# The combination of an expert block is put off by one block, between the up and the down products

### Which function is being tuned?

```python
def expert_block(args):
    xb, e = args
    hdn = jax.nn.silu(xb @ w_eg[e]) * (xb @ w_eu[e])
    return hdn @ w_ed[e]
...
y_sorted = out.reshape(n_blocks * MOE_ROW_BLOCK, d)[dest]
y_slots = jnp.zeros((m, d), y_sorted.dtype).at[order].set(y_sorted).reshape(n, k, d)
return jnp.einsum('nkd,nk->nd', y_slots, combine.astype(y_slots.dtype))
```

### What was edited?

TensorE does `up`, `combine` of the block before last, `down` of the last block, `turn`, where it did `up`, `down`, `turn`, `combine` of the last block. The first combination of a layer adds zeros, for which VectorE clears comb; the counts of `comb_ready` and `y_kept` are one higher for each layer. The release of the ring's slots (`w_free`) stands after the turn.

```diff
--- before.py
+++ after.py
@@ -1089,8 +1089,8 @@
 
                 def combine(n, last_one=False):
 
-                    pe.wait_ge(y_kept, n + 1)
-                    pe.wait_ge(comb_ready, n + 1)
+                    pe.wait_ge(y_kept, n + l + 1)
+                    pe.wait_ge(comb_ready, n + l + 1)
                     for i in range(2):
                         for c in range(4):
                             mm(zbanks[c][:, i * NP:(i + 1) * NP], yb[32 * c:32 * c + 32, i * 128:(i + 1) * 128],
@@ -1130,12 +1130,6 @@
                         last = mm(pgut[:, i * BLK:(i + 1) * BLK], gu[:, i * 128:(i + 1) * 128], fold[:, :], start=True, stop=True)
                     last.then_inc(gut_done, 1)
 
-                def turn_and_combine(n):
-
-                    turn(n)
-                    combine(n)
-                    pe.reg_add(seen, seen, 1)
-
                 def look_ahead(next_blocks):
 
                     pe.reg_mov(blocks, blocks_ahead)
@@ -1148,13 +1142,14 @@
                     more = look_ahead(next_blocks)
                     clear()
                     turn(pe.snap(seen, min_val=0, max_val=200))
-                    pe.sem_inc(combined, 1)
                     pe.reg_add(seen, seen, 1)
                     with pe.If(more > 1):
                         with pe.Fori(1, more) as b:
                             n = up(0)
+                            combine(n)
                             down(n, 0)
-                            turn_and_combine(n)
+                            turn(n)
+                            pe.reg_add(seen, seen, 1)
                     pe.wait_ge(gu_done, pe.snap(seen, min_val=0, max_val=200) + 1)
                     pe.sem_inc(w_free, 2)
 
@@ -1163,16 +1158,21 @@
                     hold(pe, seen)
                     n = up(e, rounds)
                     more = look_ahead(next_blocks)
+                    combine(n)
                     down(n, e - 1, rounds)
                     with pe.If(more > 1):
                         with pe.Fori(1, more) as b:
-                            turn_and_combine(pe.snap(seen, min_val=0, max_val=200))
-                            down(up(e, rounds), e, rounds)
+                            turn(pe.snap(seen, min_val=0, max_val=200))
+                            pe.reg_add(seen, seen, 1)
+                            n = up(e, rounds)
+                            combine(n)
+                            down(n, e, rounds)
+                    turn(pe.snap(seen, min_val=0, max_val=200))
                     held = [j for j in range(3 * e - 1, 3 * e + 2) if j not in APART]
                     if held:
                         pe.wait_ge(y_done, pe.snap(seen, min_val=1, max_val=200))
                         pe.sem_inc(w_free, len(held))
-                    turn_and_combine(pe.snap(seen, min_val=0, max_val=200))
+                    pe.reg_add(seen, seen, 1)
 
                 ahead = pe.value_load(table[0:1, 1, 0:1], min_val=1, max_val=MAXBLK)
                 pe.reg_mov(blocks_ahead, ahead)
@@ -1186,10 +1186,11 @@
                     for j in range(ROUND):
                         expert(TAIL + j, table[0:1, 1, bass.ds(er * ROUND + TAIL + j + 1, 1)], er)
                 total = pe.snap(seen, min_val=1, max_val=200)
+                combine(total)
                 down(total, N_EXP - 1)
                 pe.wait_ge(y_done, total)
                 pe.sem_inc(w_free, 1)
-                combine(total, True)
+                combine(pe.snap(total + 1, min_val=1, max_val=201), True)
 
                 pe.wait_ge(zs_kept, l + 1)
                 for i in range(2):
@@ -1760,13 +1761,15 @@
 
                 d.wait_ge(rows_spread, (l + 1) * (16 * 2))
                 banks.wait_full(d, l, f"x{KD - 1}.1")
+                V.memset(comb, 0.0).then_inc(comb_ready, 1)
+                d.sem_inc(y_kept, 1)
                 hold(d, seen)
                 with d.Fori(0, N_EXP) as e:
                     nblk = d.value_load(table[0:1, 1, bass.ds(e, 1)], min_val=1, max_val=MAXBLK)
                     with d.Fori(0, nblk) as b:
                         n = d.snap(seen, min_val=0, max_val=200)
                         at = d.snap(e * MAXBLK + b, min_val=0, max_val=N_EXP * MAXBLK - 1)
-                        d.wait_ge(comb_ready, n + 1)
+                        d.wait_ge(comb_ready, n + l + 2)
                         for i in range(2):
                             V.scalar_tensor_tensor(hit[i], drow[2 + i], slot[:, bass.ds(at, 1)], drow[i],
                                                    ALU.is_equal, ALU.mult).then_inc(hits, 1)
```

### What does the profiler show before the change?

One profiled execution on the slowest core, in us unless ns is written; L12 is line 12 of the kernel. 1 busy time (PEld: TensorE's weight loads), 2 busy tenths in 40 slices (PEclk: granted clock), 3 DMA queues, 4 the chain that ended last, 5 costly groups with the idle time before them and its releaser, 6 DMA issues.

```text
span 1044.8 us, 22182 instructions
## 1 busy us (share of the span) xinstructions
PE 951.1 (91%) x7692; PEld 593.5 (57%) x7693; DVE 378.5 (36%) x1073; ACT 293.0 (28%) x683; POOL 71.9 (7%) x146
## 2 busy tenths in 40 slices
PE   5899999999999987889999999998999899788996
PEld 2567777467855443434556776755786545344443
DVE  2227732223261332223343484132326133232334
ACT  2334664410032111101144466552013211111112
POOL 1112000000100000000002110000010000000000
PEclk9899999999999999989999999999999999999998
DMA  9996323899387999999989333179952499999992
GB/s 365 321 388 239 121 87 117 345 421 420 128 321 290 422 422 422 421 395 410 422 300 421 128 120 121 61 274 421 421 230 111 147 417 422 422 421 408 404 422 105
DMA packets 66445, 320.02 MB, mean 306 GB/s; under 512 B 6170, under 2 KB 28130, under 8 KB 29378
## 3 DMA queue, kind: packets, MB, share of 16 engines
q1 hardware_dynamic: 63552, 314.86, 75.4%
q10 hardware_dynamic: 2690, 3.70, 1.1%
q0 software_dynamic: 128, 0.40, 0.1%
HBM read 316.42 MB, written 2.52 MB: 305 GB/s over the span
## 4 chain that ended last, share of the span: by engine, by line
PE 68%; DMA 17%; DVE 5%; ACT 5%; issue 3%; SPq 1%; POOLq 0%; POOL 0%; ACTq 0%; DVEq 0%; PEldq 0%
PE ps L618 21%; DMA ring<-wstream 17%; PE ps L1121 8%; PE ps L704 8%; PE ps L1096 5%; PE ps L1109 4%; PE ps L1130 4%; PE ps L1033 3%; PE ps L1099 3%; PE ps L772 1%; ACT work L1340 1%; PE ps L656 1%; DVE work L1536 1%; DVE top L1535 1%; PE ps L938 1%
## 5 line engine op out<-in xcount | busy, mean ns | idle before, releaser
L618 PE MATMUL ps<-h,ring 128*128 128x288 f32 x512 | 131.2, 409 | 1.0 <-ACT work L1257 1.0
L1121 PE MATMUL ps<-ring,h 128*32 128x512 f32 x896 | 114.0, 617 | 18.9 <-DMA ring<-wstream 15.9
L618 PE MATMUL ps<-work,ring 128*128 128x288 f32 x512 | 128.2, 409 | 0.0
L618 PEld LDWEIGHTS ps<-h,ring 128*128 128x128 f32 x512 | 94.9, 190 | 29.1 <-issue 4.4
L618 PEld LDWEIGHTS ps<-work,ring 128*128 128x128 f32 x512 | 96.0, 190 | 25.4
L704 PE MATMUL ps<-h,ring 128*128 128x288 f32 x416 | 105.1, 412 | 1.9 <-DVE h L1505 1.9
L1412 ACT ACTIVATE mraw<-ps 128x512 f32<-128x512 f32 x64 | 38.2, 597 | 239.7 <-PE ps L1121 239.3
L1771 DVE SCALAR_TENSOR_TENSOR h<-pads,rms,h 128x288 f32<-128x288 f32 x128 | 60.7, 516 | 93.2 <-issue 93.2
L704 PEld LDWEIGHTS ps<-h,ring 128*128 128x128 f32 x416 | 79.3, 192 | 26.4 <-issue 4.5
L1130 PEld LDWEIGHTS ps<-fold,mraw 128*128 128x128 f32 x512 | 62.1, 191 | 52.1 <-ACT mraw L1412 47.7
L1130 PE MATMUL ps<-fold,mraw 128*128 128x32 f32 x512 | 69.0, 278 | 21.7 <-PE ps L1109 18.3
(11 more groups left out here) (249 smaller groups left out, 970.2 us busy)
## 6 DMA issues: line engine op xcount, KB each, us to landing
ring<-wstream SPq DMA_DIRECT2D x272, 1024.0 KB, 15.9
work<-wstream SPq DMA_DIRECT2D x16, 1024.0 KB, 20.9
work<-pages SPq DMA_DIRECT2D x32, 192.0 KB, 3.2
work<-pages SPq DMA_DIRECT2D x32, 128.0 KB, 2.2
x<-x_in SPq DMA_DIRECT2D x1, 1152.0 KB, 5.3
out_y<-h ACTq DMA_DIRECT2D x4, 288.0 KB, 2.1
cs<-consts SPq DMA_DIRECT2D x1, 834.0 KB, 26.4
h<-rows_of_tokens ACTq DMA_DIRECT2D x2, 288.0 KB, 3.2
```

What stands on the lines that cost most here:

```text
L618: last = mm(out, w[:, (k0 + k) * stride:(k0 + k) * stride + 128], rhs(k), start=(k == 0), stop=(k == n - 1))
L1121: last = mm(pgu[32 * c:32 * c + 32, :], xs[:, k, :], w[:, c * 512:(c + 1) * 512], start=(k < 4), stop=(k >= 4), skip_group_check=True)
```

### What were the times without the change?

| | before |
|---|---|
| median of 3 runs | 1046.73 us (1043.97 to 1053.59) |
| profiled execution | 1046.63 us, span 1044.8 us |
| PE busy | 951.1 us, 91% |
| DVE busy | 378.5 us, 36% |
| ACT busy | 293.0 us, 28% |
| weights by the queue of SyncE | 314.86 MB, 75.4% of 16 DMA engines' span |
| chain that ended last | PE 68%, DMA 17%, DVE 5%, ACT 5%, issue 3% |

### What did the forecast say?

TensorE's blocks and, through late ring slots, the weight transfers were taken to bound the kernel. Layer 0 at -1.5 us and layer 1 at +4.6 us summed to about +3 us: 1049.5 us, 1041 to 1057 in 8 of 10 cases.

### Faster or slower?

New time over old: 1.006, so slower.

The changed kernel takes 1056.51 us (1053.44 to 1063.84, 8 runs), the kernel before in the same comparison 1048.62 us. The ratio is 1.006, with a 95% interval of 1.0035 to 1.0085: slower by 0.6%, 6.3 us.

A forecast was written before the change was run, and what follows sets the result against it.

The forecast's parts named there:

- A block falls by 0.28 us: Expert block: with the combination behind the up product, TensorE's 0.28 us wait for ScalarE's copy of the sums is hidden.
- The release comes 2.7 us later: Ring slots: a combination (1.64 us) and a turn (1.07 us) now precede the release; where transfers lack slots, later ones slip 2.7 us.
- Layer 0: 15 blocks are TensorE's own and give back 4.2 us, net -1.5 us: Layer 0: transfers start 2.7 us late; 15 blocks from the transfer landing at 427 us give back 0.28 us each.
- Layer 1: +3.2 us at the last transfer and +1.4 us behind it: End of layer 1: late slots delay the last transfer 3.2 us; one combination more, less the wait, adds 1.4; net +4.6 us.
- second late release: Layer 1, after about 8 TensorE-bound blocks give back 2.2 us: queue lacks slots again, release 2.7 us later, +3.2 at last transfer.
- The strongest way to the other side: All 64 blocks: enough queued transfers make late releases free, saving 18 us, ending near 1029 us; faster by over 1%: 0.08.

### Why was the prediction right in its range and half the size?

The changed kernel is 0.6% slower (1056.51 us against 1048.62 us), where +3 us, no change that counts, and a range of 1041 to 1057 us were forecast. **The main cause: the weight transfers bound both layers. The change releases the ring's slots 1.8 us later in a block, and the transfers lose time in gaps, so that TensorE gets the last weights of a layer 2 to 4 us later; and it moves one combination of 1.65 us behind them, so that 1.5 to 1.8 us more follow.** In two profiles the two loops grew by 8.5 and 9.3 us: 5.3 and 6.1 us of it ahead of the last weights, 3.2 us behind them. By the ratios of the runs it is 6.3 and 7.4 us. That the time fell into the range, 0.5 us inside its end, is in part luck: layer 0 went the other way than forecast, and layer 1 came near its forecast by another route.

- *A block falls by 0.28 us, since the copy of the gate and up sums is hidden.* Right in size: 5.75 to 5.50 us. Only a part of that wait was the copy, as with the release moved elsewhere and the copy where it was it fell to 0.12 us. The gain never reached the end, because it lies between transfers that are waited for.
- *The release comes 2.7 us later.* Right in kind, too large: SyncE went on 2.9 us into a block before and 4.7 us after. Only the combination counts; the turn was placed ahead of the release too, but the release passes once the down product is done. That late release costs by itself is shown with the order of before. With only the release moved by 1.1 us the loops took 2.1 us more each, where two profiles of one loop differed by 0.6 us (the time alone leaves it open: 1.0021, interval 0.9997 to 1.0046). With it moved behind the next up product for three experts of four they took 5.7 and 5.0 us more (1.0099, interval 1.006 to 1.0138).
- *Layer 0: 15 blocks are TensorE's own and give back 4.2 us, net -1.5 us.* This is the step that failed. Layer 0 took 5.0 us more (5.7 in the second profile). In the kernel before its loop did end on TensorE, but the last up weights had landed only 0.9 us ahead of their product; released 1.1 us later the transfers already bound the end. In the changed kernel they lost 4.2 us more in gaps, 2.4 us at the start of the loop and 1.8 us behind its middle, and landed 4.1 us later. The blocks before the end saved time only until they ran into them, 202.1 us after the loop's start in place of 198.8. And with layer 0 ending on a transfer, it too had the combination behind it, 11.0 us in place of 9.2, which the prediction had counted for layer 1 alone.
- *Layer 1: +3.2 us at the last transfer and +1.4 us behind it.* Near in size: +2.0 and +1.5 us, 3.5 us in place of 4.6. The first term came by another route than forecast: against before the transfers lost 0.9 us at the start of the loop and 3.3 us from 22 to 60 us, behind stalls of TensorE, and won back 1.5 us from 120 to 160 us, where the prediction had its second late release. With the combination ahead of the last up product, 9.3 and 9.1 us follow in the two layers as before; the median was 1055.34 us in place of 1057.48, with intervals that overlap.
- *The strongest way to the other side: the late releases cost nothing and 64 blocks keep 0.28 us, 1029 us.* It didn't come. With half of layer 1's expert bytes left out of both kernels, so that no transfer was waited for, layer 1's loop took 195.0 us with the changed order and 188.3 us with that of before (one execution each): even there the saving of 0.25 us for a block was outweighed.

That last pair shows a cost which the prediction lacked: stalls of TensorE's issue of up to 3.7 us in the blocks of experts 3 to 5, with a low granted clock behind them. In the kernel with all its bytes they are there too (blocks of 11.1, 9.0 and 7.1 us), and its transfers ran at 384 GB/s from 22 to 60 us of layer 1's loop (396 in the second profile), where the kernel before, and that kernel with the release alone moved by 1.1 us, moved 421. So the 2.0 us in layer 1 are not the late release alone, and how they divide between release and stalls stays open. In layer 0 the slow first block of the changed kernel (7.1 us in place of 5.8) explains little: in a profile where the order of before had one of 7.4 us, the last weights were taken up 0.4 us later and the loop was 0.6 us longer. A kernel that keeps the early release and the hidden copy was tried in two forms. Both brought waits of their own (0.4 us for the release's guard in each block), and in both TensorE took up layer 0's last weights as late as in the changed kernel or later (206.7 and 202.9 us after the loop's start, 202.1 there), so whether the order could pay with an early release was not shown.

On the transfers, the Trainium skill, DMA: Bandwidth & Descriptors, section "Where 436 GB/s comes from", puts the ceiling of the path into SBUF at 435 GB/s. By that the transfers could hardly run faster than the 422 GB/s of these traces; the trace agrees, as no stretch of 8 us of the two kernels' loops is above 426 GB/s. The same section has transfers from HBM bound lower, at about 358 GB/s; these, with one core at work, were faster, and the measurement decides. Only gaps could make them later.

### What carries over to other kernels?

Before a wait of the busiest engine is hidden, ask how far the transfers are behind it: when the two bounds are 1 us apart, as in layer 0 here, a saving on the one shows little, and a release of buffers that slips with the reordering shows at every place where the transfers lack slots. Keep the release of a slot right behind the last product that reads it, and don't let work that could be done while the last transfer is waited for move behind it. A stage that an average share calls compute bound (PE 91%) can end on its transfers.

### What did the runs show of the hardware that was not expected?

- A release that stands behind the turn's products in the program takes effect while they run: in a block of the changed kernel the turn runs from 4.5 to 5.6 us, and SyncE went on at 4.7 us. Behind turn and combination together (2.7 us of products) it moved by 1.1 us. An increment by the sequencer marks where the issue has got to, not what TensorE has finished. The Trainium skill, TensorE: Matmul & The Clock Gate, opening table, gives TensorE's queue a depth of 64; the early release agrees with a sequencer that runs ahead, and no run here shows the depth.
- Of the 0.28 us wait of each block only a part was the copy by ScalarE. With the increment moved away from between the down product and the turn, the wait fell to 0.12 us and the block to 5.60 us, with the copy where it was. The chain of that kernel (released behind the next up product):

```profile
1002.99 0.91 PE ps L1109 x16
1003.90 0.12 issue
1004.02 1.07 PE ps L1130 x8
```

- Stalls of TensorE's issue of 1 to 4 us sit at places that depend on the program: at experts 18 to 22 in both layers of the kernel before, and at experts 3 to 5 of layer 1 in all four profiles with the changed order. Behind the longer ones the granted clock of a stretch fell to between 0.56 and 0.7, near the lower of its two levels, 1.2 GHz; there sixteen products took 3.46 us in place of 1.85. The Trainium skill, Runtime: NRT & Kernel Launch, section "Instruction fetch mechanics", says that a taken branch whose target lies outside the pages at hand forces a fetch by DMA. The traces agree as far as they go. The kernel before has a DMA queue of kind "instruction", with 5 transfers of 16 KB from 324 to 357 us, none to 434 us, 8 to 484 us and none to 530 us, and the same four counts in layer 1. This is its row for 434 to 484 us:

```profile
q8 instruction: 8, 0.13, 1.0%
```

The stalls lie in the stretches that have such transfers: the one of 2.51 us at 444.1 us has one at 444.3 us, and the one of 3.68 us, at 862.8 us of the changed order with half of the bytes, has one at 863.9 us. Not each of them stalls TensorE: in the order of before with half of layer 1's bytes the queue has its 8 transfers too, and no block of experts 18 to 22 took over 6 us. Which engine a transfer serves, and that it causes the stall, was not shown.
